# A streaming-encoder layer on 8 cores: the search for experts that two tokens share is widened from 24 to 26 of the 32 gathered tiles, with 16 owner tiles for 14, twelve tiles gathered ahead of it for ten, and six dot products ahead of the lookups for four

## The chip, the cores and the metric

The program runs on all 8 cores of one Trainium2 chip, one launch, no communication between cores. The time is the device time of the slowest core in microseconds, the median of several executions.

## What is computed

One layer over 16 learned and 256 real positions of width 2048, float32. First an attention group and a gated short convolution, their output projection and a layer norm (its result is `h1`). Then the part that this change touches, a retrieval layer over 16384 single-neuron experts:

```python
q = (xb @ w_query).reshape(PEER_BLOCK, PEER_HEADS, 2, D_HALF)      # 8 heads
s = jnp.einsum('thcd,ckd->thck', q, sub_keys)                      # 2 x 128 keys
top_s, top_i = lax.top_k(s, PEER_TOPK)                             # 16
...
best_s, best_c = lax.top_k(cand, PEER_TOPK)
idx = i1 * N_KEYS + i2                                             # 16 experts per token and head
g = jax.nn.softmax(best_s, axis=-1)
u = expert_u[idx]
a = jax.nn.gelu(jnp.einsum('thkd,td->thk', u, xb), approximate=False)
w = (g * a)
return jnp.einsum('thk,thkd->td', w, expert_v[idx])
```

Each token picks 8 x 16 = 128 experts. An expert's `u` and `v` are rows of 2048 floats each. The layer norm of `ALPHA * h1 + f` is the output.

## The kernel before

**Work and tiles.** Each core owns 32 tokens. All weights are streamed by every core through a ring of 15 slots of 1 MB. The picks of a core are 32 x 128 = 4096 rows, cut into 32 tiles of 128: tile g holds pick g % 16 of four heads (g // 16 says which four) for all 32 tokens, so a partition is a head and a token. GpSimd gathers a tile by an indirect DMA of 128 rows of 16 KB (`u` and `v` of an expert side by side), 2 MB, into a pair of slots. There are seven pairs; tile g goes to pair g % 7, and from tile 7 on `wait_pair_free` makes GpSimd wait until TensorE has used `v` of tile g - 7 (`used["v"]`).

**What is done with a tile.** VectorE's `weigh` (L1310) forms the 128 dot products of `u` with `h1`; ScalarE applies gelu and scales the tile's mixing matrix (L1000, L1004); TensorE multiplies it with `v` into PSUM (L831, L833). The engines' programs are written out by hand and every queue runs in order.

**The search for double picks.** Two tokens of a core often pick the same expert, and then its row need not be gathered twice. Tiles 8 to 31 (`ENTRIES`) are searched. For each, `key1` and `key2` are one-hot rows of the two halves of the expert's number, the latter scaled by the pick's own number (`mine`) and by its gate; TensorE sums their outer products into a 128 x 256 table (`add_to_table`, L752) and turns `key1` (L757). Then `look_up` (L765) reads the table back for each tile, and VectorE picks the entry (L1337, one read for a tile, two for an owner's). Where the sum is that of exactly two picks, one in an owner tile and the other in a tile from `KEPT` on, the second is skipped: VectorE's short chain L1353 to L1373 puts its row number out of bounds, so the gather leaves it out. The tiles numbered below `KEPT` are gathered ahead of that (`rows_ready` 1, L1271); tiles from `KEPT` = 10 on wait for `rows_ready` 2 (L1373).

**Owners.** Tiles 8, 9, 11, 12, 14, 15, ... 26, 27 (14 of them) own: an expert row in such a tile also serves the partner's token. For that VectorE writes `token_rows` (L1390) and `gate_rows` (L1399), TensorE turns the former (`turn_token_rows`, L793) and ScalarE copies it (L996). For each owner tile TensorE spreads the partners' `h1` into four PSUM banks (`spread_partner_h1`, L803), VectorE forms a second dot product (`weigh_for_partner`, L1323) and joins the second weight into the mixing matrix (L1410), which it does only after `weigh` of the next tile; TensorE's `v` of an owner tile waits for that (`mixing_joined`). `token_rows` lies in the ring's spare slot, and `weigh` of an owner tile writes its products there, so the first owner's `weigh` waits until all token rows are turned (`token_rows_turned`). `weigh` and `weigh_for_partner` take a tile as 128 x 2048 floats.

**Order in time.** VectorE: picks of the first four heads, keys of 8 tiles, picks of the other four heads, keys of 16 tiles, `weigh` of tiles 0 to 3 (`UNSKIPPED_DOTS` = 4), the lookups' reads, the short chain, the token rows, then tiles 4 to 31. TensorE: lookups 0 and 1, `v` of tile 3, the other lookups, token rows, then tile by tile; half of the first 8 tiles' table entries are added before the last query weights, half after `score_keys(1)` (L732).

```python
def make_key2(n):
    if n >= 4:
        dve.wait_ge(tabled, n - 3)
```

Of the kernel before, what the change touches and what calls it, by code (L numbers as in the profile page):

```python
# [22 lines left out]
ALU = mybir.AluOpType  # L23
# [6 lines left out]
P = 128  # L30
# [5 lines left out]
T = SEQ // CORES  # L36
J = P // T
# [18 lines left out]
TILES = BATCHES * TOPK  # L56
# [93 lines left out]
UNSKIPPED_DOTS = 4  # L150
# [4 lines left out]
def build(nc, x_all, early_in, rows_in, middle_in, weights, peer_uv, out):  # L155
# [8 lines left out]
    with ctx:  # L164
# [71 lines left out]
        pT, = reuse(pT, (2, HPG * P))  # L236
        prob, = reuse(prob, (HPG, L))
# [147 lines left out]
        def _(pool):  # L385
# [13 lines left out]
            number(OWNERS[0:2], 0)  # L399
            number(OWNERS[2::2], 2)  # L400
            number(OWNERS[3::2], 2 + len(OWNERS[2::2]))
            number(tuple(range(FIRST_OWNER + 2, LAST_OWNER + 2, PERIOD)), N_OWNERS)
            number(tuple(range(LAST_OWNER + 2, TILES)), N_ENTRIES - (TILES - LAST_OWNER - 2))
# [27 lines left out]
        def _(pe):  # L431
# [354 lines left out]
            def turn_token_rows():  # L786

                pe.wait_ge(token_rows_ready, 2)
# [18 lines left out]
            for g in range(TILES - 1):  # L807
# [9 lines left out]
                elif g == OWNERS[0] - 1:  # L817
                    spread_partner_h1(0)
# [39 lines left out]
        def _(act):  # L858
# [109 lines left out]
            def copy_key1T(group):  # L968
                act.wait_ge(key1_turned, 4 * (group + 1))
                nc.scalar.copy(key1T_places[group], ps[4 + group % 4][:, :]).then_inc(key1T_copied, 1)  # L970
# [14 lines left out]
            for group in range(FIRST_BATCH // 4, N_ENTRIES // 4):  # L985
                copy_key1T(group)
# [24 lines left out]
        def _(dve):  # L1011
# [370 lines left out]
            half = N_OWNERS // 2  # L1382

            def owners(array, c):
                lo = FIRST_OWNER + c
                return array[:, lo:lo + PERIOD * (half - 1) + 1:PERIOD]

            for c in range(2):
                grid = [P, half, J, T]
                tt(token_rows[:, c::2, :].rearrange("p m (j t) -> p m j t", j=J),  # L1390
                   iota[:, 1:T + 1].unsqueeze(1).unsqueeze(1).to_broadcast(grid),
                   owners(partner_token, c).unsqueeze(2).unsqueeze(3).to_broadcast(grid), ALU.is_equal
                   ).then_inc(token_rows_ready, 1)
                step(tt(owners(gate_sum, c), owners(gate_sum, c), owners(gate, c), ALU.subtract))
            settle()
            dve.wait_ge(token_rows_ready, 2)
# [92 lines left out]
```

## Time and profile before

| | |
|---|---|
| median of 3 executions | 440.47 us (440.18 to 441.37) |
| the profiled execution | 435.3 us, span of its slowest core (core 2) 433.5 us |
| spans of the 8 cores | 427.7 to 433.5 us |
| busy on core 2 | TensorE 317.5 us, VectorE 206.1, ScalarE 69.5, GpSimd 55.9 |
| DMA on core 2 | 140.04 MB, mean 323 GB/s |

Times in rows are microseconds from the span's start, of core 2 unless another is named. A row of a timeline is: start, length, engine, line, operation, out<-in with its shape, count, and in brackets the idle time ahead of it and what ended it. The granted clock is 1.00 for 2.4 GHz and 0.50 for 1.2 GHz; a stretch may hold both.

### The profile page before, as it was taken

What the parts mean: (1) busy time and instruction counts of PE and PEld (TensorE: products, weight loads), DVE (VectorE), ACT (ScalarE), POOL (GpSimd) and SP (SyncE); (2) the same over time, 40 slices, a digit from 0 to 9 for tenths busy, and PEclk for the clock granted to TensorE, in tenths of its full rate; (3) what the DMA queues carried; (4) which work ended last, traced back from release to release, by engine and by line L of the source; (5) the groups of instructions that cost most, each with busy time, mean ns of one, the idle gap of its engine ahead of it and who ended that gap; (6) DMA issues with size and microseconds to landing.
All of it is one profiled execution on the core that took longest, in us unless ns stands there. A gap on an engine that the chain in (4) does not pass through costs nothing. (4 is left out here: it accounts for less than half of the span.)

```text
span 433.5 us, 4933 instructions; the slowest of 8 cores (427.7 to 433.5 us)
## 1 busy us (share of the span) xinstructions
PE 317.5 (73%) x1966; PEld 144.3 (33%) x1966; DVE 206.1 (48%) x463; ACT 69.5 (16%) x181; POOL 55.9 (13%) x48
## 2 busy tenths in 40 slices
PE   4999999999798899755947477748673645557355
PEld 1344444444244554221413364424120111112122
DVE  4523000000722300120382789689986666866855
ACT  2521000000413200000120196003110100000012
POOL 2000000000000000000032002102452034134600
PEclk9999999999969658985676669975766567565668
DMA  8999999999999999999999999974999999999992
GB/s 221 322 348 343 335 348 335 340 341 340 343 345 331 341 344 342 342 335 343 347 338 339 328 343 346 343 234 171 302 321 342 342 352 346 345 344 351 344 321 85
DMA packets 16248, 140.04 MB, mean 323 GB/s; under 512 B 2092, under 2 KB 2476, under 8 KB 4282
## 3 DMA queue, kind: packets, MB, share of 16 engines
q1 hardware_dynamic: 10832, 75.77, 51.4%
q0 software_dynamic: 5056, 63.57, 42.8%
q10 hardware_dynamic: 336, 0.37, 0.3%
q8 instruction: 16, 0.26, 0.3%
q14 instruction: 8, 0.07, 0.0%
HBM read 142.99 MB, written 0.26 MB: 330 GB/s over the span
## 5 line engine op out<-in xcount | busy, mean ns | idle before, releaser
L410 POOL DMA_INDIRECT ring<-in_peer_uv,rows x30 | 42.3, 1410 | 337.1 <-PE psum L716 223.9
L1310 DVE SCALAR_TENSOR_TENSOR ring<-ring,keep,rows_sb 128x2048 f32<-128x2048 f32 x22 | 51.8, 2352 | 31.1 <-DMA ring<-in_peer_uv,rows 30.0
L831 PE MATMUL psum<-ring,hT 128*32 128x384 f32 x248 | 39.7, 726 | 25.8 <-DVE hT L1410 19.1
L803 PE MATMUL psum<-rows_sb,ckv 32*128 32x512 f32 x96 | 22.2, 1011 | 26.6 <-DVE ring L1323 26.6
L716 PE MATMUL psum<-ring,qpT 128*32 128x256 f32 x256 | 23.8, 511 | 16.5 <-DMA ring<-in_w_pq 15.8
L490 PE MATMUL psum<-ring,hT 128*128 128x512 f32 x64 | 34.9, 626 | 0.0
L1140 DVE COPY qp<-psum 128x512 f32<-128x512 f32 x1 | 0.7, 692 | 70.3 <-PE psum L507 70.3
L1323 DVE SCALAR_TENSOR_TENSOR ring<-ring,psum 128x2048 f32<-128x2048 f32 x14 | 32.0, 2288 | 0.8
L482 PE MATMUL psum<-ring,hT 128*64 128x512 f32 x128 | 30.3, 617 | 0.0
L1000 ACT ACTIVATE acted<-dot 128x1 f32<-128x1 f32 (+1 forms) x32 | 6.5, 203 | 116.3 <-DVE ring L1323 82.2
L831 PEld LDWEIGHTS psum<-ring,hT 128*32 128x32 f32 x248 | 7.2, 136 | 48.8 <-DVE hT L1410 38.5
L1310 DVE SCALAR_TENSOR_TENSOR ring<-ring,rows_sb 128x2048 f32<-128x2048 f32 x10 | 22.3, 2286 | 0.0
L449 PE MATMUL psum<-square,ckv 36*128 36x512 f32 (+1 forms) x18 | 15.3, 1041 | 6.2 <-DMA square<-in_rows 6.2
L716 PEld LDWEIGHTS psum<-ring,qpT 128*32 128x32 f32 x256 | 8.6, 136 | 30.3 <-DMA ring<-in_w_pq 23.1
L833 PEld LDWEIGHTS psum<-ring,hT 128*32 128x32 f32 x248 | 10.8, 154 | 22.1 <-issue 22.1
L833 PE MATMUL psum<-ring,hT 128*32 128x128 f32 x248 | 17.5, 368 | 0.0
L492 PEld LDWEIGHTS psum<-ring,hT 128*128 128x128 f32 x64 | 12.2, 190 | 15.3 <-issue 15.3
L752 PE MATMUL psum<-prob,ring 128*128 128x256 f32 x24 | 10.7, 545 | 7.5 <-DVE prob L1288 7.5
L803 PEld LDWEIGHTS psum<-rows_sb,ckv 32*128 32x128 f32 x96 | 5.6, 275 | 31.4 <-DVE ring L1323 31.2
L1237 DVE COPY hT<-psum 128x256 f32<-128x256 f32 x2 | 0.8, 425 | 30.9 <-PE psum L732 30.9
L1337 DVE SCALAR_TENSOR_TENSOR own_h<-count,key,psum 128x128 f32<-128x128 f32 x38 | 11.5, 346 | 5.4 <-PE psum L765 5.4
L482 PEld LDWEIGHTS psum<-ring,hT 128*64 128x64 f32 x128 | 8.8, 141 | 15.1 <-issue 14.6
(271 smaller groups left out, 433.4 us busy)
## 6 DMA issues: line engine op xcount, KB each, us to landing
ring<-in_w_ch SPq DMA_DIRECT2D x16, 1024.0 KB, 22.3
ring<-in_w_wo SPq DMA_DIRECT2D x16, 1024.0 KB, 27.8
ring<-in_w_pq SPq DMA_DIRECT2D x16, 1024.0 KB, 30.7
ring<-in_w_b SPq DMA_DIRECT2D x8, 1024.0 KB, 20.6
ring<-in_w_kvq SPq DMA_DIRECT2D x8, 960.0 KB, 20.8
ring<-in_w_uq SPq DMA_DIRECT2D x3, 768.0 KB, 18.6
ring<-in_x_all SPq DMA_DIRECT2D x2, 1024.0 KB, 9.5
ring<-in_w_uk SPq DMA_DIRECT2D x2, 1024.0 KB, 14.1
```

The source lines that it names most:

```text
L410: pool.indirect_dma_start(o, None, source, bass.IndirectOffsetOnAxis(ap=index, axis=0), bounds_check=pieces * N_KEYS * N_KEYS - 1, oob_is_ ...
L449: mm(ps[spread_banks[n]][:, 0:w], row_blocks[:, n * P:(n + 1) * P], row_chunks[:, 0:w], start=True, stop=True).then_inc(rows_spread, 1)
L482: last = mm(ps[which][rows_of(g, 64), :], hT[:, k, 0:64], ch_part(k, which, g), start=k == 0, stop=k == KT - 1)
L490: mm(ps[4 + t][:, :], hT[:, k, t * P:(t + 1) * P], kvq_part(k, 0, KV_RANK), start=k == 0, stop=k == KT - 1)
L492: last = mm(ps[2][:, t * D_ROPE:(t + 1) * D_ROPE], hT[:, k, t * P:(t + 1) * P], kvq_part(k, KV_RANK, D_ROPE), start=k == 0 and t == 0, sto ...
L716: last = mm(ps[batch][rows_of(j), 0:2 * D_HALF], h1T[:, k % J, (k // J) * T:(k // J + 1) * T], w[:, kk, j], start=k == 0, stop=k == KT - 1)
L803: last = mm(ps[4 + j][:, :], token_rowsT(i)[rows_of(j), :], h1_rows[rows_of(j), j * 512:(j + 1) * 512], start=True, stop=True)
L831: mm(out_most[rows_of(j), :], mixing[:, g, :], v_part(g, j, 0, 3), start=False, stop=False)
L833: last = mm(out_rest[rows_of(j), :], mixing[:, g, :], v_part(g, j, 3, 1), start=False, stop=False)
L1310: ins = nc.vector.scalar_tensor_tensor(out=spare_slot if owner else slot("u", g), in0=slot("u", g), scalar=1.0 if g < KEPT else keep[:, g: ...
L1323: nc.vector.scalar_tensor_tensor(out=slot("u", g), in0=slot("u", g), scalar=1.0, in1=partner_h1, op0=ALU.mult, op1=ALU.mult, accum_out=dot ...
L1337: ins = nc.vector.scalar_tensor_tensor(out=key_distance[:, 2 * (n % 2) + lo // N_KEYS, :], in0=iota, scalar=key[:, 1, g:g + 1], in1=ps[2 + ...
```

## The change

Six numbers and what follows from them. The search takes in tiles 6 to 31 (26). Owners are 6 to 11, 12, 13, 15, 16, 18, 19, 21, 22, 24, 25 (16). Twelve tiles are gathered without its answer (`KEPT` = 12). Six dot products come ahead of the lookups. The owners fall into three sets of even spacing (6, 5 and 5 tiles), so three `token_rows` operations take the place of two. A seventh group of turned keys goes into `pT`. The first owner now is the first tile after the lookups.

```diff
-KEPT, FIRST_OWNER, LAST_OWNER, PERIOD = 10, 8, 27, 3
+KEPT, FIRST_OWNER, LAST_OWNER, PERIOD = 12, 6, 25, 3
 ENTRIES = tuple(range(FIRST_OWNER, TILES))
-OWNERS = tuple(g for g in ENTRIES if g <= LAST_OWNER and (g - FIRST_OWNER) % PERIOD < PERIOD - 1)
+OWNERS = tuple(g for g in ENTRIES if g < KEPT or g <= LAST_OWNER and (g - KEPT) % PERIOD < PERIOD - 1)
...
-UNSKIPPED_DOTS = 4
+OWNER_SETS = (slice(0, KEPT_OWNERS), slice(KEPT_OWNERS, N_OWNERS, 2), slice(KEPT_OWNERS + 1, N_OWNERS, 2))
+N_GROUPS = -(-N_ENTRIES // 4)
+UNSKIPPED_DOTS = 6
...
+        key1T_places += [pT[:, 0, :]]
...
-                pe.wait_ge(token_rows_ready, 2)
+                pe.wait_ge(token_rows_ready, len(OWNER_SETS))
...
                     for n in range(2, N_ENTRIES):
                         look_up(n)
                     turn_token_rows()
-                elif g == OWNERS[0] - 1:
                     spread_partner_h1(0)
...
             for n in range(FIRST_BATCH, N_ENTRIES):
                 g, i = ENTRIES[n], n - FIRST_BATCH
+                if n >= TOPK:
+                    act.wait_ge(key1_turned, n - TOPK + 1)
...
-            for c in range(2):
-                grid = [P, half, J, T]
-                tt(token_rows[:, c::2, :].rearrange("p m (j t) -> p m j t", j=J),
+            for c, owner_set in enumerate(OWNER_SETS):
+                grid = [P, len(OWNERS[owner_set]), J, T]
+                tt(token_rows[:, owner_set, :].rearrange("p m (j t) -> p m j t", j=J),
                    iota[:, 1:T + 1].unsqueeze(1).unsqueeze(1).to_broadcast(grid),
```

VectorE after the short chain, before the change (line 1310 is `weigh`, 1323 `weigh_for_partner`, 1410 the join; `gathered0` is the semaphore of pair 0):

```order
L1390 TENSOR_TENSOR ring<-count,partner_token 128x7x128 [waits vec_step]
L1394 TENSOR_TENSOR gate_sum<-gate_sum,gate 128x7
L1390 TENSOR_TENSOR ring<-count,partner_token 128x7x128
L1394 TENSOR_TENSOR gate_sum<-gate_sum,gate 128x7
L1399 TENSOR_TENSOR qpT<-ring,gate_sum 128x7x32 [waits token_rows_ready,vec_step]
L1399 TENSOR_TENSOR qpT<-ring,gate_sum 128x7x32
L1310 SCALAR_TENSOR_TENSOR ring,dot<-ring,rows_sb 128x2048 [waits gathered4]
L1310 SCALAR_TENSOR_TENSOR ring,dot<-ring,rows_sb 128x2048 [waits gathered5]
L1310 SCALAR_TENSOR_TENSOR ring,dot<-ring,rows_sb 128x2048 [waits gathered6]
L1310 SCALAR_TENSOR_TENSOR ring,dot<-ring,rows_sb 128x2048 [waits gathered0]
L1310 SCALAR_TENSOR_TENSOR ring,dot<-ring,rows_sb 128x2048 [waits gathered1,vec_step,token_rows_turned]
```

The same place of VectorE with the change (1396 and 1405 write the token and gate rows, 1317 is `weigh`, 1330 `weigh_for_partner`, 1416 the join):

```order
L1396 TENSOR_TENSOR ring<-count,partner_token 128x768 [waits vec_step]
L1400 TENSOR_TENSOR gate_sum<-gate_sum,gate 128x6
L1396 TENSOR_TENSOR ring<-count,partner_token 128x5x128
L1400 TENSOR_TENSOR gate_sum<-gate_sum,gate 128x5
L1396 TENSOR_TENSOR ring<-count,partner_token 128x5x128
L1400 TENSOR_TENSOR gate_sum<-gate_sum,gate 128x5
L1405 TENSOR_TENSOR qpT<-ring,gate_sum 128x192 [waits token_rows_ready,vec_step]
L1405 TENSOR_TENSOR qpT<-ring,gate_sum 128x5x32 x2
L1317 SCALAR_TENSOR_TENSOR ring,dot<-ring,rows_sb 128x2048 [waits gathered6,vec_step,token_rows_turned]
L1330 SCALAR_TENSOR_TENSOR ring,dot<-ring,psum 128x2048 [waits vec_step,partner_h1_ready]
L1317 SCALAR_TENSOR_TENSOR ring,dot<-ring,rows_sb 128x2048 [waits gathered0]
L1416 SCALAR_TENSOR_TENSOR hT<-qpT,acted,hT 128x32 [waits mixing_ready]
```

Between the token rows and the first wait for them to be turned stood four plain tiles (4 to 7); now none stands there, and tile 6 needs two dot products, the next tile's and a join before its `v` can be used.

TensorE after the last lookup, with the change (798 turns token rows, 808 spreads `h1`, 835 and 837 are `v`); before it, the last turn (793) was followed by `v` of tiles 4, 5 and 6, which wait for `mixing_ready` only, and the first spread stood behind them:

```order
L798 MATMUL psum<-early,ring 128x128 [waits token_rows_ready]
L798 MATMUL psum<-early,ring 128x128 x7
L798 MATMUL psum<-early,ring 128x128 [waits token_rowsT_copied]
L798 MATMUL psum<-early,ring 128x128 x3
L798 MATMUL psum<-early,ring 128x128 [waits token_rowsT_copied]
L798 MATMUL psum<-early,ring 128x128 x3
L808 MATMUL psum<-rows_sb,ckv 128x512 [waits token_rowsT_copied]
L808 MATMUL psum<-rows_sb,ckv 128x512 x3
L808 MATMUL psum<-rows_sb,ckv 128x512 [waits u_used]
L808 MATMUL psum<-rows_sb,ckv 128x512 x3
L835 MATMUL psum<-ring,hT 32x384 [waits gathered6,mixing_joined]
```

Two spreads and the turns of two more token rows moved ahead of the first `v` behind the lookups, and that `v` is an owner's.

GpSimd's gathers, before the change and with it (lines 410 and 415):

```order
L410 DMA ring<-in_peer_uv,rows 128x4096 [waits pq_used,rows_ready]
L410 DMA ring<-in_peer_uv,rows 128x4096 [waits pq_used] x6
L410 DMA ring<-in_peer_uv,rows 128x4096 [waits v_used] x3
L410 DMA ring<-in_peer_uv,rows 128x4096 [waits v_used,rows_ready]
L410 DMA ring<-in_peer_uv,rows 128x4096 [waits v_used] x19
```

```order
L415 DMA ring<-in_peer_uv,rows 128x4096 [waits pq_used,rows_ready]
L415 DMA ring<-in_peer_uv,rows 128x4096 [waits pq_used] x6
L415 DMA ring<-in_peer_uv,rows 128x4096 [waits v_used] x5
L415 DMA ring<-in_peer_uv,rows 128x4096 [waits v_used,rows_ready]
L415 DMA ring<-in_peer_uv,rows 128x4096 [waits v_used] x17
```

The wait for the search stood at tile 10, and now stands at tile 12.

## Rows read from the trace of the kernel before

**Rows 1.** The page: DMA busy tenths and GB/s in 40 equal slices.

```profile
DMA  8999999999999999999999999974999999999992
...
GB/s 221 322 348 343 335 348 335 340 341 340 343 345 331 341 344 342 342 335 343 347 338 339 328 343 346 343 234 171 302 321 342 342 352 346 345 344 351 344 321 85
```

**Rows 2.** Time of two cores: span and mean granted clock.

```profile
core 2: 433.5 us, clock 0.793
...
core 4: 432.9 us, clock 0.795
```

**Rows 3.** The page: the gather queue; packets, MB, share of 16 engines.

```profile
q0 software_dynamic: 5056, 63.57, 42.8%
```

**Rows 4.** Core 2 by stretch: length, engines, PE clock, DMA share, GB/s.

```profile
288.70:294.10 5.40, 0.57 (x3) 0.57 (x4) 5.02 (x23) 0.00 (x0) 0.99 (x1) 0.50 0.19 76
294.10:299.70 5.60, 4.62 (x33) 2.94 (x35) 5.60 (x6) 2.98 (x8) 0.00 (x0) 0.50 0.90 319
299.70:303.50 3.80, 3.73 (x44) 1.20 (x36) 3.80 (x5) 0.83 (x4) 2.36 (x2) 0.74 0.04 17
303.50:320.00 16.50, 10.86 (x88) 3.52 (x88) 16.28 (x17) 2.26 (x9) 7.28 (x6) 0.69 0.98 303
320.00:420.00 100.00, 52.38 (x380) 16.33 (x373) 68.80 (x70) 9.50 (x37) 31.78 (x19) 0.62 0.99 345
```

**Rows 5.** Timeline of GpSimd, core 2: gathers of tiles 7, 10, 11, 15, 16.

```profile
268.07 1.14 POOL L410 DMA_INDIRECT ring<-in_peer_uv,rows  x1 [29.02 <-PE psum L833]
...
291.27 0.99 POOL L410 DMA_INDIRECT ring<-in_peer_uv,rows  x1 [18.55 <-DVE rows L1373]
...
300.60 1.17 POOL L410 DMA_INDIRECT ring<-in_peer_uv,rows  x1 [8.34 <-PE psum L833]
...
312.93 2.55 POOL L410 DMA_INDIRECT ring<-in_peer_uv,rows  x1 [5.44 <-PE psum L833]
...
317.60 0.99 POOL L410 DMA_INDIRECT ring<-in_peer_uv,rows  x1 [2.13 <-PE psum L833]
```

**Rows 6.** Timeline of VectorE, core 2: start, length, line, tile, idle before.

```profile
240.15 0.42 DVE L1237 COPY hT<-psum 128x256 f32<-128x256 f32 x1 [5.69 <-PE psum L732]
...
261.64 2.28 DVE L1310 SCALAR_TENSOR_TENSOR ring<-ring,rows_sb 128x2048 f32<-128x2048 f32 x1
...
270.82 0.35 DVE L1337 SCALAR_TENSOR_TENSOR own_h<-count,key,psum 128x128 f32<-128x128 f32 x1 [0.21 <-PE psum L765]
...
287.81 0.19 DVE L1353 TENSOR_TENSOR partner<-id_sum,count 128x32 f32<-128x32 f32 x1
...
290.30 0.18 DVE L1373 CAST rows<-row_f 128x22 uint32<-128x22 f32 x1
...
291.23 1.17 DVE L1390 TENSOR_TENSOR ring<-count,partner_token 128x896 f32<-128x896 f32 x1
...
312.27 2.35 DVE L1310 SCALAR_TENSOR_TENSOR ring<-ring,keep,rows_sb 128x2048 f32<-128x2048 f32 x1
...
317.17 2.29 DVE L1323 SCALAR_TENSOR_TENSOR ring<-ring,psum 128x2048 f32<-128x2048 f32 x1
```

**Rows 7.** Timelines of TensorE and ScalarE (copy of turned token rows), core 2.

```profile
239.91 1.06 PE L752 MATMUL psum<-prob,ring 128*128 128x256 f32 x2
...
293.53 3.34 PE L793 MATMUL psum<-early,ring 128*128 128x128 f32 x14 [6.27 <-DVE ring L1390]
...
303.77 0.85 PE L831 MATMUL psum<-ring,hT 128*32 128x384 f32 x8
...
310.17 1.51 PE L831 MATMUL psum<-ring,hT 128*32 128x384 f32 x8 [0.97 <-DVE hT L1410]
...
311.45 0.65 PE L833 MATMUL psum<-ring,hT 128*32 128x128 f32 x8
...
312.41 2.09 PE L803 MATMUL psum<-rows_sb,ckv 32*128 32x512 f32 x8 [0.30 <-DVE ring L1323]
...
295.53 0.58 ACT L996 COPY ckv<-psum 128x512 f32<-128x512 f32 x1 [0.27 <-PE psum L793]
```

More of the change, by code:

```diff
@@ L398, in _ @@
             pool.wait_ge(counted, 1)
[L399 to L403, printed above, removed]
+            number(OWNERS[0:KEPT_OWNERS], 0)
+            number(OWNERS[KEPT_OWNERS::2], KEPT_OWNERS)
+            number(OWNERS[KEPT_OWNERS + 1::2], KEPT_OWNERS + len(OWNERS[KEPT_OWNERS::2]))
+            between = tuple(range(KEPT + 2, LAST_OWNER + 2, PERIOD))
+            beyond = tuple(g for g in range(LAST_OWNER + 1, TILES) if g not in between)
+            number(between, N_OWNERS)
+            number(beyond, N_OWNERS + len(between))
             pool.wait_ge(counted, 6)
@@ L984, in _ @@
                                      ).then_inc(key1_made[1], 1)
-            for group in range(FIRST_BATCH // 4, N_ENTRIES // 4):
+            for group in range(FIRST_BATCH // 4, N_GROUPS):
                 copy_key1T(group)
@@ L1381, in _, with at_tiles @@
                      op1=ALU.mult))
[L1382 to L1386, printed above, removed]
-            for c in range(2):
-                grid = [P, half, J, T]
-                tt(token_rows[:, c::2, :].rearrange("p m (j t) -> p m j t", j=J),
+            def at_tiles(array, c):
+                tiles = OWNERS[OWNER_SETS[c]]
+                return array[:, tiles[0]:tiles[-1] + 1:tiles[1] - tiles[0]]
+            for c, owner_set in enumerate(OWNER_SETS):
+                grid = [P, len(OWNERS[owner_set]), J, T]
+                tt(token_rows[:, owner_set, :].rearrange("p m (j t) -> p m j t", j=J),
                    iota[:, 1:T + 1].unsqueeze(1).unsqueeze(1).to_broadcast(grid),
-                   owners(partner_token, c).unsqueeze(2).unsqueeze(3).to_broadcast(grid), ALU.is_equal
+                   at_tiles(partner_token, c).unsqueeze(2).unsqueeze(3).to_broadcast(grid), ALU.is_equal
                    ).then_inc(token_rows_ready, 1)
-                step(tt(owners(gate_sum, c), owners(gate_sum, c), owners(gate, c), ALU.subtract))
+                step(tt(at_tiles(gate_sum, c), at_tiles(gate_sum, c), at_tiles(gate, c), ALU.subtract))
             settle()
-            dve.wait_ge(token_rows_ready, 2)
-            for c in range(2):
-                grid = [P, half, T]
-                step(tt(gate_rows[:, c::2, :], token_rows[:, c::2, 0:T],
-                        owners(gate_sum, c).unsqueeze(2).to_broadcast(grid), ALU.mult))
+            dve.wait_ge(token_rows_ready, len(OWNER_SETS))
+            for c, owner_set in enumerate(OWNER_SETS):
+                grid = [P, len(OWNERS[owner_set]), T]
+                step(tt(gate_rows[:, owner_set, :], token_rows[:, owner_set, 0:T],
+                        at_tiles(gate_sum, c).unsqueeze(2).to_broadcast(grid), ALU.mult))
             for g in range(UNSKIPPED_DOTS, TILES):
```

5 lines of the change are left out of this document (3 added, 2 removed).

## The prediction

> **What bounds the kernel now.** First the slices of the page [rows 1]: the DMA engines are 90% busy or more in all but the first two slices, slices 27 and 28, and the last. So the kernel is bound by what it loads, and can only be changed by the bytes and by the two holes. The bytes first: 32 tiles of 128 rows of 16,384 bytes would be 67.11 MB in the gather queue; it moved 63.57 MB [rows 3], so core 2 skipped 216 rows. I counted the skips from the reference's own picks, by the rule of the search (exactly two equal picks, one in an owner tile, the other in a tile from `KEPT` on), and get 216 for core 2 as well, and 207, 222, 216, 201, 244, 228, 233, 220 for cores 0 to 7. That count is not a reading of the profile, but the queue's bytes bear it out.
>
> Then the holes, by stretch [rows 4]: from 288.7 to 294.1 the DMA share is 0.19, from 299.7 to 303.5 it is 0.04. That is 4.4 + 3.6 = 8.0 us lost. The gathers say why [rows 5]. Tile 10 is issued at 291.27, released by L1373, the end of the search; its data flow from 294.1, 2.9 us later. Tile 11 needs `v` of tile 4, which stands behind the token rows, and goes out at 300.60, data from 303.5, again 2.9 us. After that the DMA share is 0.98 and 0.99 up to 420, but at 303 GB/s until 320 and at 345 GB/s from there [rows 4]. At 345 GB/s a row of 16,384 bytes costs 47.5 ns. VectorE is busy 68.8 us of the 100 from 320 on [rows 4], so it follows the DMA there.
>
> What sets the end is thus: when the data flow again for good, plus the rows still to come, plus a tail that the change leaves alone. Before, on core 2: 303.5, and 21 tiles with 201 skips (15 of the 216 fall into tile 10), 2487 rows.
>
> **Rows saved.** The same count for the change gives 236, 247, 266, 238, 262, 255, 265, 258 skips: 50 more on core 2, 18 more on core 4. Tiles 10 and 11 skip none now, tile 12 skips 5 on core 2. From tile 13 on there are 19 x 128 - 261 = 2171 rows on core 2. On core 4 it is 2454 rows from tile 11 before and 2177 from tile 13 after.
>
> **The first dot product is later by 1.4 us.** Ten tiles instead of eight have their keys made before the second picks. `make_key2` of the tenth waits for six table entries, and TensorE adds only five before `score_keys(1)`. Before, VectorE began the second picks at 240.15, as soon as that was done [rows 6]; TensorE's next table entry ran from 239.91 for 1.06 us [rows 7], to 240.97. Now VectorE waits for it and then makes two halves of `key2`, about 0.3 us each: 241.55. Waiting behind VectorE is all that follows, since 16 tiles remain as before: first dot at 261.64 + 1.4 = 263.0 [rows 6]. The gather of tile 7 goes from 268.07 [rows 5] to 269.4. Tile 6 keeps the DMA engines busy to about 271, so this costs between 0 and 1.3 us there, and the hole further down swallows it in any case. I count it at nothing but as lateness.
>
> **Six dots for four.** A dot lasts 2.28 us and starts each 2.21 us (261.64 to the first lookup read at 270.82 holds four and a short memset) [rows 6]. The reads start at 270.82 + 1.4 + 4.4 = 276.6. Meanwhile `v` of tiles 3 and 4 frees pairs for tiles 10 and 11, so five tiles of 6.1 us follow tile 6 and DMA is fed until about 303.
>
> **Lookups.** 24 tiles took from 270.82 to 287.81, 17.0 us [rows 6]. There are 42 reads for 38, and eight owners in a row; an owner's lookup and its two reads take about 0.8 us a tile where turns are taken between two PSUM banks. Two more owners give 1.5 us. The short chain begins at 295.1, and L1373 ends it 2.5 us later (287.81 to 290.30): 297.6, which is 7.3 us later than now. Tile 12 is issued at 298.6, data from 301.5, before the engines run dry at 303. **The first hole closes.**
>
> **The second hole grows.** Tile 12 lasts to about 309. Tile 13 needs `v` of tile 6, which is an owner now. Step by step:
> - token rows from 291.23 + 7.3 = 298.5. Two operations for 14 owners ran until TensorE could turn them at 293.53 [rows 6, 7], 2.3 us; three for 16 owners take 2.7: 301.2.
> - 14 turns took 3.34 us [rows 7]; 16 take 3.8: 305.1. VectorE waits for it with `weigh(6)`; before, four dots of other tiles lay there and hid it. Here it costs 3 us of VectorE.
> - `weigh(6)` to 307.3. Beside it ScalarE copies (0.58 us) and TensorE spreads (2.09 us) [rows 7]: 307.8. So the partner's dot runs 307.8 to 310.0, `weigh(7)` to 312.3, the join to 312.6.
> - `v` of tile 6: tile 8's ran from 310.17 to 312.10, 1.93 us [rows 7], and the gather followed at 312.93 [rows 5]. So 314.5, and tile 13 is issued at 315.3, data from 318.2.
>
> Two things move this. At the granted clock 1.00 the first part of a `v` takes 0.85 us and not 1.51 [rows 7], which brings 317.2. And GpSimd's part of a gather takes 0.99 us at 317.60 but 2.55 us at 312.93 [rows 5]: at the former VectorE runs a partner's dot, which reads PSUM, at the latter a `weigh`, which reads two arrays of SBUF and ends 1.7 us after the gather began [rows 6]. At 315.3 a `weigh` is running (tile 8, after the second partner's dot): up to 1.7 us more, 319.9. I take the middle, 318.7, with 317.2 and 319.9 as ends. Behind it the releases come every 4.7 us (two dots and a join per owner) against 5.5 us for a tile of data, so the queue stays just fed and then fills.
>
> The Trainium skill, SBUF — State Buffer, in its box on descriptors that GpSimd generates, says that GpSimd waits for a shared port pair that certain VectorE operations lock for their whole length, and its list of such operations takes in those with two SBUF inputs. The long gather agrees [rows 5, 6]. By the rule alone tile 13 would be held until its `weigh` ends and the restart would be 319.9; by a price of 0.99 us for each gather it would be 318.2.
>
> **The sum.** Core 2: restart 318.7 - 303.5 = +15.2 us; rows 2171 - 2487 = -316, x 47.5 ns = -15.0 us; together +0.2. Core 4, taken with the same shift: 2177 - 2454 = -277 rows, -13.2 us, together +2.0. The slow stretch after the restart at 303.5, 16.5 us at 303 and not 345 GB/s, cost 2.0 us [rows 4]; it followed four gathers in a burst, and the new restart has one gather every 4.7 us. Nothing in the trace says that it comes back, nothing that it does not: I take half, -1.0. Core 2 then 433.5 + 0.2 - 1.0 = 432.7, core 4 432.9 + 2.0 - 1.0 = 433.9 [rows 2]. The slowest core goes from 433.5 to 433.9, +0.4 us. The profiled execution took 435.3 us, 1.8 more than its span and 5 less than the median of the runs; the difference carries over: 440.47 + 0.4 = **440.9 us**. In words: the skips grow by 256 on the eight cores, 32 or 1.5 us each, and the later restart eats them.
>
> **The rivals.**
> - *No change within 0.3%* (1.3 us, about what the measurement can tell), the sum above: chance 0.43.
> - *The restart is early and quick.* TensorE at full clock, no gather held, no slow stretch: restart +13.7 us, core 4 13.7 - 13.2 - 2.0 = -1.5, so 431.5 against 433.5: 438.4 us. For it: the clock was back at 1.00 for tile 7's `v` at 303.77 [rows 7]; against: TensorE stands idle for 6 us ahead of the turns, after which the clock was 0.50 before [rows 4, 7]. 0.27, with all that ends faster by over 0.3%.
> - *The restart is late.* Low clock throughout, tile 13 held behind a `weigh`, the slow stretch again: +16.4 - 13.2 = +3.2 on core 4, 436.1: 443.1 us. It decides from a restart at 319.5 on core 2. 0.27. The rule named above leads here.
> - *VectorE becomes the bound.* From 305.1 it has 26 dots, 16 partner's dots of 2.25 us and 16 joins of 0.2: 98 us, to 403. The data last past 420. This would need tiles of 3.9 us. 0.01.
> - *The second hole does not open*, because tile 13 finds its pair free: then 8.0 us and the rows are won, below 432 us. The order of VectorE's program speaks against it. 0.02.
>
> Faster 0.29, same 0.43, slower 0.28. The range: from the early restart, 438.0, to the late one, 443.3, which leaves 2 in 10 outside.
>
> **What would show it.** First `weigh` at 263.0, the first read at 276.6, the end of the search at 297.6. No hole at 288 to 303; one hole from about 309 to 318. An idle time of about 3 us ahead of the first `weigh` after the lookups, ended by TensorE's turns. The gather of tile 13 near 315.3, and whether it lasts 1.0 or over 2 us. The gather queue at 67.11 MB less 266 rows, 62.75 MB, on core 2. The prediction is wrong if tile 13 goes out before 313 or after 318, if the stretch behind the restart stays below 345 GB/s for long, or if a second hole opens between tiles 13 and 14.

## The result: 443.5 us, slower by 1.0%, and the profile after

The changed kernel took 443.50 us (median of 11 executions, 442.52 to 446.02), the kernel before 439.12 us in the same session (11, 436.31 to 441.37): ratio 1.0104, 95% interval 1.0078 to 1.0131. Forecast were 440.9 and a range up to 443.3. On another chip later the ratio was 1.0052 (1.0024 to 1.0080), 442.12 against 439.02 us. In some executions the cores of one die show a lower granted clock and the time is some per cent longer; three of the six executions behind the 435.04 us of x2_owner8 below were such, and the other three took 430.6 to 432.9 us.

The changed kernel's page (of core 6, its slowest: DMA busy tenths, GB/s, gather queue), to be read beside [rows 1, 3]:

```profile
DMA  8999999999999999999999997599759999999991
GB/s 220 327 342 345 337 339 334 342 334 345 341 345 344 331 339 346 336 346 343 344 338 311 344 347 269 195 308 338 308 159 306 343 333 346 352 347 343 344 341 71
...
q0 software_dynamic: 5056, 62.77, 41.9%
```

The hole of slice 28 in [rows 1] has gone, and one stands in slices 29 and 30. The dip in slices 25 and 26 is another one: on this core the first `weigh` came late (266.4), and the DMA engines stood nearly idle for 7.0 us from 271.3, until tile 7's data came. Two cores have 2.75 us there and five nothing; on all eight the later hole takes it in. The queue moved 67.11 - 62.77 = 4.34 MB less than all rows, 265 skips, as counted for core 6. By stretch on core 2, where [rows 4] had two holes (columns as there):

```profile
306.00:309.00 3.00, 1.09 (x8) 0.51 (x8) 3.00 (x3) 0.53 (x2) 0.00 (x0) 0.50 0.85 300
309.00:316.00 7.00, 5.70 (x48) 1.53 (x40) 7.00 (x9) 0.53 (x2) 2.49 (x1) 0.66 0.02 5
316.00:324.00 8.00, 4.78 (x32) 1.34 (x32) 8.00 (x10) 1.05 (x4) 3.09 (x2) 0.78 0.99 387
324.00:345.00 21.00, 16.60 (x120) 4.94 (x124) 20.71 (x22) 2.62 (x10) 11.70 (x5) 0.59 0.97 312
345.00:420.00 75.00, 39.05 (x304) 12.66 (x300) 53.42 (x55) 7.87 (x30) 26.84 (x16) 0.61 0.98 340
```

One hole of 7 us (7.5 to 11.5 us on the eight cores when counted in stretches of 0.25 us), then a short fast stretch, then 21 us at 312 GB/s: the slow stretch of [rows 4] is there again. The chain into the hole on core 2, from VectorE, TensorE and GpSimd:

```profile
260.70 2.29 DVE L1317 SCALAR_TENSOR_TENSOR ring<-ring,rows_sb 128x2048 f32<-128x2048 f32 x1
...
295.33 0.18 DVE L1380 CAST rows<-row_f 128x20 uint32<-128x20 f32 x1
...
302.76 2.29 DVE L1317 SCALAR_TENSOR_TENSOR ring<-ring,rows_sb 128x2048 f32<-128x2048 f32 x1 [2.91 <-PE psum L798]
305.56 2.29 DVE L1330 SCALAR_TENSOR_TENSOR ring<-ring,psum 128x2048 f32<-128x2048 f32 x1 [0.49 <-PE psum L808]
...
309.98 0.25 DVE L1416 SCALAR_TENSOR_TENSOR hT<-qpT,acted,hT 128x32 f32<-128x32 f32 x1
...
312.38 2.29 DVE L1317 SCALAR_TENSOR_TENSOR ring<-ring,rows_sb 128x2048 f32<-128x2048 f32 x1
```

```profile
298.96 3.76 PE L798 MATMUL psum<-early,ring 128*128 128x128 f32 x16 [6.68 <-DVE ring L1396]
...
303.40 2.09 PE L808 MATMUL psum<-rows_sb,ckv 32*128 32x512 f32 x8 [0.68 <-ACT qp L1003]
...
310.28 1.51 PE L835 MATMUL psum<-ring,hT 128*32 128x384 f32 x8 [0.29 <-DVE hT L1416]
```

```profile
296.30 0.99 POOL L415 DMA_INDIRECT ring<-in_peer_uv,rows  x1 [18.79 <-DVE rows L1380]
313.04 2.49 POOL L415 DMA_INDIRECT ring<-in_peer_uv,rows  x1 [15.76 <-PE psum L837]
```

The wait of 2.91 us for TensorE's turns stands ahead of the first owner's `weigh`, the two dots and the join follow, and tile 13's gather goes out 52.3 us after the first `weigh` (313.04 - 260.70). It lasts 2.49 us: a `weigh` began at 312.38.

Means over the eight cores of the two profiled executions (the data's start from stretches of 0.25 us) add up to the span:

| us | before | after |
|---|---|---|
| first `weigh` | 261.1 | 262.3 |
| from there to the gather behind the last hole (tile 11; tile 13) | 38.8 | 52.5 |
| from the gather to its data | 2.9 | 3.8 |
| from the data to the end | 128.6 | 115.7 |
| span | 431.3 | 434.2 |

So +1.2, +13.7, +0.9, -12.95: +2.9 us on a mean core. The first `weigh` alone scatters from 259.7 to 266.4 over the cores, and its mean differs by 1 us between two profiles of the changed kernel (262.3 and 263.3), so 1.2 us is a rough figure. The executions on the second chip agree with the sum: there the mean core took 432.8 us before (16 executions) and 435.3 after (11), and the slowest core stood 4.7 us above the mean in both.

### The profile page after: what moved, and what is told of

It reads as the page before. It is cut to its first block and busy times, and to the rows that moved or that the text cites. A ratio compares the mean times of both kernels' runs of the same rounds, so it can differ in the third digit from the quotient of the medians.

```text
span 437.8 us, 5021 instructions; the slowest of 8 cores (432.1 to 437.8 us)
## 1 busy us (share of the span) xinstructions
PE 319.9 (73%) x1994; PEld 145.3 (33%) x1994; DVE 212.9 (49%) x486; ACT 70.0 (16%) x182; POOL 61.0 (14%) x48
## 3 DMA queue, kind: packets, MB, share of 16 engines
q0 software_dynamic: 5056, 62.77, 41.9%
## 5 line engine op out<-in xcount | busy, mean ns | idle before, releaser
L415 POOL DMA_INDIRECT ring<-in_peer_uv,rows x30 | 48.6, 1620 | 339.9 <-DVE rows L1278 217.4
L835 PE MATMUL psum<-ring,hT 128*32 128x384 f32 x248 | 38.1, 698 | 28.8 <-DVE hT L1416 15.6
L1317 DVE SCALAR_TENSOR_TENSOR ring<-ring,keep,rows_sb 128x2048 f32<-128x2048 f32 x20 | 47.0, 2352 | 20.5 <-DMA ring<-in_peer_uv,rows 20.1
L1330 DVE SCALAR_TENSOR_TENSOR ring<-ring,psum 128x2048 f32<-128x2048 f32 x16 | 36.6, 2287 | 1.2 <-PE psum L808 0.5
L1317 DVE SCALAR_TENSOR_TENSOR ring<-ring,rows_sb 128x2048 f32<-128x2048 f32 x12 | 27.1, 2287 | 2.9 <-PE psum L798 2.9
L835 PEld LDWEIGHTS psum<-ring,hT 128*32 128x32 f32 x248 | 6.7, 131 | 52.3 <-DVE hT L1416 36.5
L497 PEld LDWEIGHTS psum<-ring,hT 128*128 128x128 f32 x64 | 12.2, 190 | 15.3 <-issue 15.3
L808 PE MATMUL psum<-rows_sb,qp 32*128 32x512 f32 x32 | 7.8, 1073 | 12.8 <-DVE ring L1330 12.8
L837 PE MATMUL psum<-ring,hT 128*32 128x128 f32 x248 | 16.2, 343 | 0.0
L1344 DVE SCALAR_TENSOR_TENSOR own_h<-count,key,psum 128x128 f32<-128x128 f32 x42 | 12.7, 345 | 5.7 <-PE psum L770 5.7
L757 PE MATMUL psum<-square,ring 128*128 128x256 f32 x24 | 8.9, 470 | 8.5 <-DVE square L1295 8.5
L477 PE MATMUL psum<-early,ring 128*128 128x128 f32 (+1 forms) x48 | 13.4, 393 | 0.0
## 6 DMA issues: line engine op xcount, KB each, us to landing
ring<-in_w_kvq SPq DMA_DIRECT2D x8, 960.0 KB, 21.6
```

The lines of the kernel that those rows point to most:

```text
L415: pool.indirect_dma_start(o, None, source, bass.IndirectOffsetOnAxis(ap=index, axis=0), bounds_check=pieces * N_KEYS * N_KEYS - 1, oob_is_ ...
L477: last = nc.tensor.transpose(ps[4 + k % 4][:, lo:lo + n], slot("x", t)[0:n, k * P:(k + 1) * P], ident[0:n, 0:n])
L808: last = mm(ps[4 + j][:, :], token_rowsT(i)[rows_of(j), :], h1_rows[rows_of(j), j * 512:(j + 1) * 512], start=True, stop=True)
L835: mm(out_most[rows_of(j), :], mixing[:, g, :], v_part(g, j, 0, 3), start=False, stop=False)
L837: last = mm(out_rest[rows_of(j), :], mixing[:, g, :], v_part(g, j, 3, 1), start=False, stop=False)
L1317: ins = nc.vector.scalar_tensor_tensor(out=spare_slot if owner else slot("u", g), in0=slot("u", g), scalar=1.0 if g < KEPT else keep[:, g: ...
```

## The experiments

Each is an edit of the changed kernel. The ratio is to the kernel before on the same chip. "13" is the mean time from the first `weigh` to tile 13's gather, "end" from the data behind it to the end of the span, both from one profile of each run and in us.

| run | ratio (95%) | 13 | end |
|---|---|---|---|
| changed kernel, twice | 1.0104 (1.0078-1.0131), 1.0052 (1.0024-1.0080) | 52.5, 52.5 | 115.7, 116.1 |
| x1_adds | 1.0025 (0.9995-1.0056) | 52.5 | 115.9 |
| x3_warm | 1.0068 (1.0033-1.0103) | 51.9 | 116.1 |
| x4_dots4 | 1.0090 (1.0055-1.0124) | 48.2 | |
| x2_owner8, twice | 0.9892 (0.9829-0.9954), 0.9854 (0.9810-0.9898) | 42.9, 43.8 | no hole |
| x5_first7 | 0.9940 (0.9908-0.9972) | 46.3 | |
| x7_last28 | 0.9849 (0.9803-0.9894) | 44.6 | no hole |
| x8_owner8_dots4 | 1.0010 (0.9975-1.0044) | 43.1 | |
| y2_late_gather | 1.0135 (1.0098-1.0171) | 55.6 | 115.7 |
| x6_noskip, twice | 1.0196 (1.0151-1.0241), 1.0253 (1.0216-1.0290) | 52.5, 52.8 | 126.4, 124.2 |
| z4_none | 1.0232 (1.0202-1.0262) | 52.0 | 124.2 |
| z1_even | 1.0026 (0.9999-1.0053) | 51.7 | 114.4 |
| z6_one_each | 1.0016 (0.9976-1.0056) | 52.1 | 113.4 |
| z5_but_one | 1.0253 (1.0195-1.0311) | 51.9 | 122.1 |
| z2_every8th | 1.0106 (1.0070-1.0141) | 51.7 | 118.9 |
| z3_first16 | 1.0105 (1.0076-1.0133) | 51.7 | 118.0 |

**What makes tile 13 late.** First the wait at the tenth key, and the owners 6 and 7:

```diff
-            for n in range(FIRST_BATCH // 2):
+            for n in range(FIRST_BATCH // 2 + 1):
```

> The changed kernel (443.5 us), but TensorE adds six and not five table entries before the last query weights, so that VectorE's tenth key2 is made before the second picks and not after score_keys(1). Theory A (the later first dot product, 1.4 us, is carried through to the end, since everything from there is a chain): the second picks start with score_keys(1) again, the span from the first dot to the end stays 172 us on a core, and the time falls by 1.4 us to about 442.1. Rival B (the early lateness is absorbed in the hole of the DMA queue, and the loss comes from the transfers themselves): no change, 443.5.

440.13 us against 439.81 before. VectorE's wait of `key2` has gone: after `score_keys(1)` the picks (L1244) start at once, where in the changed kernel two halves of `key2` (L1295) waited and ran ahead of them (core 2 of each, the changed kernel first):

```profile
239.40 0.35 DVE L1295 TENSOR_SCALAR prob<-count,key 128x128 f32<-128x128 f32 x1 [4.96 <-PE psum L757]
...
239.91 0.42 DVE L1244 COPY hT<-psum 128x256 f32<-128x256 f32 x1
```

```profile
237.24 0.42 DVE L1244 COPY hT<-psum 128x256 f32<-128x256 f32 x1 [2.11 <-PE psum L737]
```

The changed kernel did not run on this chip. By the ratios the gain is 0.3 to 0.8%, 1.2 to 3.5 us; the 1.4 forecast lies in it, but the interval overlaps with the changed kernel's second one.

```diff
-KEPT, FIRST_OWNER, LAST_OWNER, PERIOD = 12, 6, 25, 3
+KEPT, FIRST_OWNER, LAST_OWNER, PERIOD = 12, 8, 25, 3
```

> The changed kernel with the search and the owners starting at tile 8 again (14 owners, twelve tiles ahead, six dots ahead): tiles 6 and 7 are plain. It skips 35 rows fewer per core, which costs 1.7 us. Theory A (the hole is made by the first owner standing right behind the search): the gather of tile 13 goes out about 45 us after the first dot and not 52.3, the hole nearly closes, the first dot is 1.4 us earlier, and the time falls by 6 to 7 us to about 437. Rival B (the transfers themselves are slow behind the six dots): the hole closes but the time falls by under 2 us.

435.04 us: faster than both kernels, and again beside the changed kernel on another chip:

> The version with FIRST_OWNER = 8 beside the change on one chip: 8.5 us less than the change (7.2 in span less first dot product, the rest in the spread over cores), 0.98 to 0.99 times the kernel before. If the gain was the chip's, it will be under 3 us.

433.47 us against 442.12 for the changed kernel. Tile 13 goes out 9.6 us sooner (8.7 in the second run), and no hole is left behind the lookups (core 2 of the first run, by stretch):

```profile
300.00:309.00 9.00, 5.50 (x56) 1.63 (x49) 8.89 (x10) 1.05 (x4) 2.48 (x2) 0.81 1.00 344
309.00:316.00 7.00, 4.76 (x32) 1.42 (x32) 7.00 (x8) 1.05 (x4) 4.21 (x2) 0.76 1.00 339
316.00:324.00 8.00, 3.94 (x48) 1.46 (x48) 8.00 (x11) 1.05 (x4) 3.04 (x3) 1.00 1.00 354
324.00:345.00 21.00, 15.68 (x120) 4.93 (x116) 18.09 (x20) 2.63 (x10) 7.10 (x4) 0.62 1.00 345
```

Nor is there a slow stretch on this core. What is left are gaps of 1.5 to 4.5 us at 271, ahead of tile 7's data, on five of the eight cores. The rows that this version loads more (2219 for 2185 from tile 13 on) count for little beside that. So the owners 6 and 7 cost more than the change gains, and the twelve early tiles with the six dots are worth having without them. One plain tile instead of two:

```diff
+KEPT, FIRST_OWNER, LAST_OWNER, PERIOD = 12, 7, 25, 3
```

> The change with FIRST_OWNER = 7: 15 owners, 25 searched tiles, and tile 6 is a plain tile again, so its one dot product runs while TensorE turns the token rows, and its v waits for no second dot product and no join. A count of the picks gives 1894 skips on the 8 cores for 2027, 17 rows or 0.8 us a core more to load. Theory A (the loss lies in tile 13's release, which an owner as first tile behind the lookups makes late): the gather of tile 13 comes about 4 us earlier, near 48 us after the first dot product for 52.3, tile 14 follows at about 53; the hole shrinks to half. Span less start of the first dot product about 168.5 for 172.0, time about 440 for 443.5. Rival B (the eighth, ninth and tenth key made early, and six dots, cost the time; the hole is only where it shows): no change beyond the rows, 443 to 444.

443.39 against 446.54 before, on a chip on which the kernel before takes 7 us more than on the others. Tile 13 goes out at 46.3 and tile 14 at 50.9, 2 us sooner still than theory A's 48 and 53; the `weigh` of the plain tile runs under the turns. Two edits that were to change the way to tile 13 without touching the owners:

```diff
+                    for n in range(8):
+                        mm(ps[4][:, 0:W // 2], ident, h1_alpha[:, 0:W // 2], start=True, stop=True)
                     turn_token_rows()
```

> The changed kernel with eight dummy matrix products on TensorE in the 6 us in which it waits for the token rows. Theory A with the clock as a part of the chain: the granted clock is 1.00 for the turns, the first spread and the v of tile 6, the gather of tile 13 goes out 2 to 2.5 us earlier after the first dot (50 for 52.3) and lasts 1.0 and not 2.5 us, since it then falls beside the partner's dot; the time falls by 2.5 to 4 us to 439.5 to 441. Rival (VectorE's own operations set the chain, the clock does not matter): within 0.5 us of 443.5.

Missed: 442.34. The first eight turns were quick, but the granted clock, 0.75 from 302 to 306, was back at 0.50 from there to 314 (core 2, TensorE):

```profile
302.59 1.09 PE L798 MATMUL psum<-early,ring 128*128 128x128 f32 x8 [3.15 <-DVE ring L1398]
303.92 1.92 PE L798 MATMUL psum<-early,ring 128*128 128x128 f32 x8 [0.24 <-ACT ckv L1005]
306.52 2.09 PE L808 MATMUL psum<-rows_sb,ckv 32*128 32x512 f32 x8 [0.68 <-ACT qp L1005]
```

So the `v` that matters ran at the lower level (1.2 GHz) again, and tile 13 came only 0.6 us sooner, about what the turns had gained (3.25 us for 3.76). What a quick `v` would have given is not shown.

```diff
-UNSKIPPED_DOTS = 6
+UNSKIPPED_DOTS = 4
```

> The changed kernel with four dots ahead of the lookups, as before: tiles 4 and 5 come behind the search. Theory A: the search ends 4.4 us earlier and VectorE no longer waits for the turns, but tile 11 needs the v of tile 4, which now stands behind the turns and the first spread; one hole of about 12 us ahead of tile 11, and 256 more rows behind the restart: about 1.5 to 2 us slower than the changed kernel, 445. Rival (the six dots are what costs, as they delay the search): the time falls by 3 to 4 us to 440.

442.73, where theory A had 445 and the rival 440; by the ratio it is as slow as the changed kernel. Tile 13 is 4 us sooner, but tile 11, whose `v` of tile 4 now stands behind turns and spread, waits until 41.3 and the hole opens there. The same edit on the version with `FIRST_OWNER = 8`:

> The version with FIRST_OWNER = 8, but four dot products ahead of the lookups instead of six; twelve tiles are still gathered without the search. It tells apart which part closes the first hole. Theory A (the twelve tiles close it, the dots only feed them): the v of tile 4 stands behind the lookups and the turns, so tile 11 goes out 2 us late at about 34 us after the first dot; the search ends 4.4 us earlier and tile 13 goes out earlier: 435 to 437 for 435.0. Rival B (both are needed, since tiles 10 and 11 wait for v of tiles 3 and 4): a hole of 4 us opens again ahead of tile 11, 439 to 440.

447.41 against 446.54: rival B. Tile 11 goes out at 39.1, as before the change, and the gain of 1.1 to 1.5% has gone. Twelve early tiles need the six dots. And two more owners at the end:

```diff
+KEPT, FIRST_OWNER, LAST_OWNER, PERIOD = 12, 8, 28, 3
```

> The version with FIRST_OWNER = 8 and LAST_OWNER = 28 in place of 25: owners 8 to 13, 15, 16, 18, 19, 21, 22, 24, 25, 27 and 28, 16 of them as in the change, still 24 searched tiles. A count gives 1872 skips for 1745, 16 rows a core. Theory A (bytes set the tail): 0.75 us less than the version it is made from, span less first dot 164.0 for 164.8, time 434 to 435 for 435.0; lookups and turns are longer by about 1 us, which no hole shows as the DMA engines have several us of data then. Rival B (two owners near the end add 2 x 2.4 us of VectorE work behind the last data): 436 to 437.

440.25 against 446.54, ratio 0.9849: its interval and the two of x2_owner8 overlap, so the runs don't say whether the two owners help. Either version beats the kernel before by more than 1%, and the changed kernel was slower than that one on both of its chips.

**The held gather.**

```diff
                 wait_pair_free(pool, g)
+                if g == KEPT + 1:
+                    for n in range(9):
+                        nc.gpsimd.iota(count_i[:, :], [[1, N_KEYS + TILES]], base=0, channel_multiplier=0
+                                       ).then_inc(counted, 1)
+                        pool.wait_ge(counted, 7 + n)
```

> The change with nine small iotas of GpSimd ahead of the gather of tile 13 alone, about 3 us of its own work after the v of tile 6 has freed the pair; nothing else is moved. The gather then starts at 55.4 us after the first dot product for 52.4, beside a partner's dot product, and should last 1.0 and not 2.5 us. Theory A (the restart of the data sets the end, one for one, and the held gather is part of it): data start 3.0 less 1.5 = 1.5 us later, and the end with them, span less first dot 173.4 for 171.9. Theory B (the issue counts, the held time is no loss): 3.0 us later, 174.9. Rival C (the rest of the queue or VectorE sets the end): no change.

Beside it ran the changed kernel once more:

> The changed kernel itself, as the common base of the three others on their chip. One of the chips used moves 335 to 338 GB/s a core in the weight stream and the other 340 to 345, so times of different chips are compared only through the kernel before. Expected: 1.010 times the kernel before; span less start of the first dot product 171.9, data after tile 13's gather flow until 115.7 us before the span's end.

GpSimd and VectorE, core 0 (L1322 is `weigh`, L1335 the partner's dot here):

```profile
314.78 2.29 DVE L1335 SCALAR_TENSOR_TENSOR ring<-ring,psum 128x2048 f32<-128x2048 f32 x1
316.02 1.00 POOL L415 DMA_INDIRECT ring<-in_peer_uv,rows  x1 [0.79 <-POOL count_i L426]
```

Issued 3.1 us later, beside a dot product that reads PSUM, the gather lasts 1.00 for 2.50 us on all eight cores, and its data start only 1.6 us later. So the held part delays the data. What it costs at the end is less sure: span less first `weigh` rose from 172.3 to 173.5 in the profiles, as theory A has it (173.4), but the time rose by 2.8 us, from 442.12 to 444.95, which is nearer to theory B's 3.0. The Trainium skill, SBUF — State Buffer, section Who interferes with whom, states that a VectorE instruction with two SBUF inputs contends with a GpSimd instruction that reads SBUF, and one with at most one such input does not (outside modes that take both ports). An indirect gather reads its row numbers from SBUF, and both sides stand in rows: 2.49 us beside an operation on two arrays of SBUF, 1.00 beside one that reads PSUM.

**What a skipped row is worth.** No row skipped:

```diff
-            owned_from, skip_from = ID0 + P * N_OWNERS, ID0 + P * KEPT_OWNERS
+            owned_from, skip_from = ID0 + P * N_OWNERS, 2 * ID0
```

> The change with a bound that no pair meets, so that no row is skipped; keys, table, lookups, token rows and the owners' second dot products all stay. This prices a skipped row. Theory A (the tail is bound by bytes at 345 GB/s, 47.5 ns a row): 2027 skips, 253 a core, come back as 12.0 us: 455.5 for 443.5, span less first dot 184. Rival B (the tail is bound in part by VectorE, two dots and a join for an owner tile at 4.7 us, or skipped rows cost a part of their time anyway): a row costs under 35 ns, and the time is below 452.

455.84 us against 446.54 before, ratio 1.0196. That is 0.9 to 1.4% above the changed kernel's ratios, on the side of rival B (under 35 ns a row), but the changed kernel had not run on that chip. Beside it:

> No row skipped, everything else of the change kept, now beside the change on one chip. Theory A (a row is worth its bytes, 47.5 ns): from the restart to the end 11.7 us more than in the change (247 rows), and 12.0 in the time. Theory B (a row is worth 43 to 44 ns, as the first pair of traces says: 12.95 us for 293 rows): 10.7 us. Theory C (18 to 30 ns, as the ratios of two chips said): 5 to 8 us.

450.92 against 442.12 us on one chip: 8.8 us for 253 rows, 35 ns each, and 8.1 us of it from the restart on (124.2 for 116.1). That lies between theories B and C. The end of the data suggests why. DMA busy tenths of the last 27 us, 0.675 us a digit: the changed kernel's core 2, then core 2 with no row skipped:

```profile
DMA  9998998999999999797766542211100100000082
```

```profile
DMA  9999889899799899989999998999830000000073
```

Without skips all 16 engines end together; with skips they drop out one by one over some 9 us. So I left out rows by constants, 16 a tile in tiles 12 to 27, whether or not another tile had them, and only where they lie differs. The core of the edit (for the four runs the mask is partition mod 8 = tile mod 8; partition mod 8 = 3; partition below 16; none):

```diff
-            link(tt(skipped[:, :], skipped[:, :], paired[:, :], ALU.mult))
+            link(tt(skipped[:, :], mask[:, :], mask[:, :], ALU.mult))
```

> What a skipped row is worth, by where it lies. Here the rows skipped are not those that the search finds: in tiles 12 to 27 the 16 partitions whose number modulo 8 is the tile's number modulo 8 are left out of the gather (256 rows, 240 of them after the restart), so every group of partitions loses equally many. The search, its table and the owners' second dot products all stay. Theory A (each of the 16 DMA engines works through its own part of the rows, and the end waits for the engine with the fewest skips; found skips lie unevenly, so they are worth 33 to 36 ns each): 16 skips on every engine, a row is worth its full 47.5 ns, 11.4 us less than with none skipped. Rival B (any skipped row is worth 35 ns, since its descriptor costs something): 8.4 us less.

> As the even version, but the 16 partitions left out are 3, 11, 19, ... in every one of tiles 12 to 27. Theory A: if the DMA engines take rows by partition modulo 16, all skips fall on two of them and the end does not move, 0 us less than with none skipped; if they take them in blocks of eight neighbours, it is the full 11.4 us. Rival B (place is of no account): 8.4 us less in either case.

> As the even version, but the 16 partitions left out are 0 to 15 in every one of tiles 12 to 27. Theory A: 0 us less than with none skipped if the engines take blocks of eight neighbours, the full 11.4 us if they take partitions modulo 16: the opposite of the version with every eighth. Rival B: 8.4 us less.

> The same operations with no row left out: the base of the three others on their chip. 450.5 to 451.5 us, 1.025 times the kernel before, and 124 us from the restart of the data to the end.

440.24, 444.42, 444.09 and 450.12 us: 9.9, 5.7 and 6.0 us less than with none. So place counts, which refutes rival B. But even skips gave 9.9 us and not theory A's 11.4, and neither way of dealing rows that theory A named fits, since both uneven ones lie between. Core 0 of z2_every8th, the last 27 us:

```profile
DMA  8999999999845454454544545443200000000055
GB/s 376 401 388 461 401 382 419 388 388 364 279 194 231 170 231 206 206 231 206 218 206 206 231 188 218 194 200 158 85 12 0 0 0 0 0 0 0 0 202 187
```

Half of the engines are done 12 us ahead of the others. That fits the Trainium skill, DMA: Bandwidth & Descriptors, section on the descriptor swizzle, which has for a transfer of 1 MiB to 128 partitions: engine = 8 x (partition // 64) + (partition // 4) mod 8. By this the partitions left out here all belong to the even engines, and the first 16 partitions to only four engines. The half that works on moves 206 GB/s, 26 an engine for 345 / 16 = 21.6. Over 12 us that is 2.4 us gained, less than half of the 5.7; where the rest comes from is not shown. Nor do engines without skips always end together: in z3_first16 twelve have none by the rule, and the share falls first to 0.6 to 0.7 and then to 0.5 (core 0, last 27 us):

```profile
DMA  9999798978966776776655545455320000000055
```

The test of the rule:

> As the even version, skips by constants in place of those that the search finds, but dealt by the rule that engine = 8 x (partition // 64) + (partition // 4) mod 8, from the descriptor swizzle section of DMA: Bandwidth & Descriptors in the Trainium skill. In each of tiles 12 to 27 one partition of each engine's eight is left out (partition mod 4 = tile mod 4, the lower four of the eight): 256 rows, 16 on each engine. If the rule holds here it equals the even version, about 10 us less than with none skipped (1.0232 times the kernel before), so 1.003 times the kernel before, with the DMA share high up to the last 4 us of data.

> As z6_one_each, but partitions 92 to 95 are never left out, so that by the rule engine 15 has no skip and the other fifteen have 16 each: 240 rows in place of 256. Theory A (the last engine sets the end, and runs somewhat faster once the others are done, as the eight busy engines did that moved 206 GB/s together, 26 each for 21.6): engine 15 has 15 rows more than the others after the restart, 9.5 us at 0.63 us a row; only 1 to 4 us less than with none skipped, 1.014 to 1.021 times the kernel before, and the share of the DMA engines stands near 0.1 for several us ahead of the end. Rival B (a skipped row has one price wherever it lies): 15/16 of the gain of z6_one_each, 0.6 us behind it.

440.17 and 450.04 us, against 440.45 before. One engine without skips, 15 rows more than the others from tile 13 on, takes all or nearly all of the gain of 240 skipped rows: the ratio is 1.0253 for the 1.0232 of z4_none, the time from data to end 122.1 us for 124.2 (tried for one engine, number 15). Core 0 of z5_but_one, its last 27 us:

```profile
DMA  9999989989898974000000000001000000000055
GB/s 352 364 364 352 316 303 364 340 316 340 328 346 352 413 322 176 30 24 24 24 36 24 24 24 24 30 24 49 30 0 0 0 0 0 0 0 0 0 190 199
```

Fifteen engines stop together, and one goes on alone at 24 GB/s, one row of 16,384 bytes each 0.68 us. Theory A in kind, and a larger loss than it asked (ratio 1.0253 for 1.014 to 1.021). The same page, in the section on why a DMA increments its semaphore by 16, says that the engines of a transfer finish independently and that it has landed only when all have; this row agrees.

## Why the prediction was wrong

The chain was foreseen; the sizes of its costs were not. Three terms of the sum failed, each by about 1 us and each to the same side: the slow stretch, put at half; the price of a skipped row, 47.5 ns; and the restart, put in the middle of its bounds. Point by point:

- **Rows, skips, first hole: right.** The queue's bytes and the counts agree. The first hole closed; the search ended 34.6 us after the first `weigh`, as forecast (297.6 - 263.0).
- **First dot later by 1.4 us: right in mechanism, and in size as far as profiles can tell.** 1.2 us in the mean of eight, and without the wait the picks start at once. The gap ahead of tile 7's data, put at 0 to 1.3 us, was 2.75 us on two cores and 7.0 on a third; as forecast, the later hole took it in.
- **The chain to tile 13: right.** 52.3 us after the first `weigh` forecast, 52.5 measured; on core 2 the turns' end, the partner's dot and the gather each came within 0.1 us of their forecast when counted from the first `weigh`. One owner less at its head shortens it by 6.2 us, two by 9.6 and 8.7, and the time with it.
- **"I take the middle, 318.7": too low.** The restart counted from the first `weigh` was forecast at 55.7 us and came at 56.3, as the gather was held on every core (bound: 56.9).
- **"I take half, -1.0", the slow stretch: wrong.** It came back: on core 2, 21 us at 312 and not 345 GB/s are 2.0 us, as before. From 10 to 25 us behind the restart the mean of the eight cores was 317 GB/s before, and 323 and 320 in the changed kernel's two profiles; the two profiles of x2_owner8, which have no hole there, have 343 and 338 in the same time behind tile 13's gather. So it came with a restart, also behind single gathers and not only behind a burst. What makes it is open.
- **"Rows x 47.5 ns": too much.** From the restart on, the mean core had 2478 rows before and 2185 after: 293 x 47.5 = 13.9 us, measured 12.95. Of these, 256 rows are two whole tiles, 16 rows from every engine; the other 37 are found skips, which lie unevenly. By the rule above, applied to the picks as counted, the engine with the fewest has 8.1 skips before (mean of cores, from tile 11) and 9.25 after (from tile 13), where the mean engine has 13.1 and 15.4. At 16 x 47.5 = 760 ns that is 0.9 us gained, not 1.8, and with 12.2 for the whole tiles 13.1 in all, an estimate that fits the 12.95. Core 5 bears it out: one of its engines has 6 skips, the fewest of any core, and it needed the longest from data to end in both profiles, 117.1 and 118.2 us. But the estimate holds only between two kernels that both have found skips. Against none skipped it gives 7.0 us for the measured 8.1, for even skips 11.4 for 9.8, and for the two uneven ones nothing for 5.3 and 6.2. So the fullest engine is a part of the price and not the whole.

In the mean of cores the prediction's terms say +1.4 + 13.8 - 13.9 - 1.0 = +0.3 us; measured is +2.9. Of the 2.6 between, 0.95 is the rows, 1.0 the slow stretch, 0.8 the later restart, less 0.2 for the first dot. These come from one profile of each kernel and are good to about 1 us. The time rose by 3.1 us on the second chip and by 4.4 on the first; where the first chip's other 1.3 us come from is not shown, as the slowest core's distance from the mean is the same in both kernels on the second chip. The forecast also stood on a base that was too high, 440.47 us from three executions for 439.12 from eleven: with the latter it would have been 439.5, so that luck hid 1.35 us of the 4.0 by which the change was missed.

The rival that happened in kind is the late restart, with +2.6 us by its own terms. That its 443.1 lies so near to 443.5 is luck of the same base. I gave it 0.27, though its three conditions were the ones that rows had shown before ([rows 4, 5, 7]); the forecast instead took the middle of each of two open costs, and each lay toward its bad end. One reading of rows was wrong without effect: in [rows 1] only the first slice and not the first two is below 90%.

The change as a whole is two with opposite signs: twelve early tiles with six dots (the version x2_owner8: 1.1 to 1.5% faster), and the owners 6 and 7, which put a chain of turn, copy, spread, two dots and a join ahead of tile 13 (8.65 us back on the one chip that ran both, the later first dot within it) for 35 more skips a core, 1.7 us at most.

## What to carry to other kernels

Where a queue is bound by its bytes, ask what a saved transfer takes off the fullest DMA engine, and don't go by the mean rate alone: 16 skips on each of 16 engines gave 10 us, 16 on fifteen of them next to none, and 32 on each of eight 5.7. Look at how the DMA share falls at the end: a slope means that engines are unevenly loaded. And ask of each unit of work placed first behind a serial step (here an owner tile behind the lookups) what its release carries; plain work there hides the step, and here a hole cost its length and the slow stretch behind it.

## What the hardware showed

- GpSimd's part of a gather that meets a running `weigh` ends 0.86 us after that `weigh` does, even though the next VectorE operation has begun (313.04 + 2.49 = 315.53, the `weigh` ended at 314.67).
- After GpSimd's part of tile 13's gather the data start either about 0.5 or about 2.0 us later, with no pattern over the cores that the runs show (changed kernel, eight cores, quarter-microsecond stretches: 0.5, 0.75 or 2.0 to 2.25).
- At the end of a core's gathers eight DMA engines at work moved 206 GB/s (z2_every8th, core 0) and one alone 24 (z5_but_one, core 0); all sixteen moved 345 (core 2 before, 320 to 420).
- One of the chips moved 335 GB/s a core in the weight stream (30 to 220 us, mean of eight cores) for 336.5 to 340 on the others. The kernel before took 446.5 us on it for 439 to 440.5, and the version that skips no row 455.8 for 450.9. Times of different chips compare only through the kernel before.
